# Three edits to an eight-core streaming encoder step: ring order of weight slots, place of the S5 factor request, and VectorE turning the band values

**Profiler page.** One profiled execution on the slowest core, in us unless ns is written; L12 is line 12 of the kernel. 1 busy time (PEld: TensorE's weight loads), 2 busy tenths in 40 slices (PEclk: granted clock), 3 DMA queues, 4 the chain that ended last, 5 costly groups with the idle time before them and its releaser, 6 DMA issues.

```text
span 711.9 us, 12648 instructions; the slowest of 8 cores (708.6 to 711.9 us)
## 1 busy us (share of the span) xinstructions
PE 696.8 (98%) x5337; PEld 675.4 (95%) x5337; DVE 350.4 (49%) x827; ACT 186.3 (26%) x330; POOL 170.5 (24%) x154
## 2 busy tenths in 40 slices
PE   7999999999999999999989999999999999999995
PEld 7899999999999999999989999999989999999995
DVE  3740293146698899996041356144373452333312
ACT  4787442132110111111103121021021201543223
POOL 1001273221223312412213123125145423000011
PEclk9999999999999999999999999999999999999998
DMA  8999523343524436473167943967839849999461
GB/s 237 328 328 308 166 90 115 124 139 84 148 83 136 131 121 175 144 200 122 37 193 234 229 124 116 279 167 238 237 110 284 232 162 285 312 336 333 128 207 67
DMA packets 49820, 133.40 MB, mean 187 GB/s; under 512 B 9252, under 2 KB 18340, under 8 KB 49220
## 3 DMA queue, kind: packets, MB, share of 16 engines
q1 hardware_dynamic: 37396, 112.63, 52.2%
q10 hardware_dynamic: 12368, 19.96, 8.8%
HBM read 118.95 MB, written 15.66 MB: 189 GB/s over the span
## 4 chain that ended last, share of the span: by engine, by line
PE 92%; DMA 4%; DVE 2%; SPq 1%; ACT 1%; POOL 0%; issue 0%; DVEq 0%; ACTq 0%
PE G L725 21%; PE G L742 17%; PE G L743 16%; PE G L744 16%; PE G L1127 8%; DMA wr<-w_all 3%; DMA Vt<-s_inputs 1%; PE X L943 1%; PE X L742 1%; DVE VT L1967 1%; PE X L853 1%; PE G L1142 1%; PE X L743 1%; PE X L744 1%; PE X L803 1%; PE X L1005 1%
## 5 line engine op out<-in xcount | busy, mean ns | idle before, releaser
L742 PE MATMUL G<-xhi,wparts 128*128 128x256 f32 (+2 forms) x784 | 251.9, 321 | 0.0
L743 PE MATMUL G<-xlo,wparts 128*128 128x256 f32 (+2 forms) x784 | 249.8, 319 | 0.0
L744 PE MATMUL G<-xhi,wparts 128*128 128x256 f32 (+2 forms) x784 | 249.1, 318 | 0.0
L742 PEld LDWEIGHTS G<-xhi,wparts 128*128 128x128 f32 x784 | 147.3, 188 | 1.9 <-issue 1.7
L744 PEld LDWEIGHTS G<-xhi,wparts 128*128 128x128 f32 x784 | 147.7, 188 | 0.0
L743 PEld LDWEIGHTS G<-xlo,wparts 128*128 128x128 f32 x784 | 147.4, 188 | 0.0
L643 POOL TENSOR_TENSOR wparts<-wr,wparts 128x1024 fp32r<-128x1024 f32 x33 | 82.1, 2489 | 244.5 <-ACT wparts L1218 244.5
L725 PE MATMUL G<-xs,wr 128*128 128x144 f32 (+1 forms) x928 | 118.7, 286 | 2.4 <-DMA wr<-w_all 2.4
L725 PEld LDWEIGHTS G<-xs,wr 128*128 128x128 f32 x928 | 116.1, 189 | 3.4 <-DMA wr<-w_all 3.1
L1218 ACT ACTIVATE wparts<-wr 128x1024 fp32r<-128x1024 f32 x36 | 38.1, 1059 | 137.6 <-PE G L744 132.4
L1967 DVE STREAM_TRANSPOSE VT<-Vt 32x256 f32<-32x256 f32 x64 | 27.9, 436 | 43.3 <-DMA Vt<-s_inputs 42.5
(11 more groups left out here) (405 smaller groups left out, 843.6 us busy)
## 6 DMA issues: line engine op xcount, KB each, us to landing
wr<-w_all SPq DMA_DIRECT2D x107, 512.0 KB, 6.6
w_mid<-w_all SPq DMA_DIRECT2D x28, 512.0 KB, 8.0
w_late<-w_all SPq DMA_DIRECT2D x16, 512.0 KB, 12.8
xt<-x_tok SPq DMA_DIRECT2D x9, 512.0 KB, 9.8
xraw<-x SPq DMA_DIRECT2D x7, 656.0 KB, 18.3
xraw<-x SPq DMA_DIRECT2D x7, 384.0 KB, 15.1
xs<-x_tok SPq DMA_DIRECT2D x5, 512.0 KB, 8.6
abias<-bias_p ACTq DMA_DIRECT2D x4, 640.0 KB, 10.8
```

What stands on the lines that cost most here:

```text
L742: mm(o, whi[:, kh, k % 8], xhi[r][:, k], start=(k == 0), stop=False)
L743: mm(o, whi[:, kh, k % 8], xlo[r][:, k], start=False, stop=False)
L744: return mm(o, wlo[:, kh, k % 8], xhi[r][:, k], start=False, stop=(k == KT - 1))
```

**Old kernel.**

- median of 3 runs: 713.78 us (712.78 to 713.85)
- the profiled execution, its slowest core's span: 713.96 us, 711.9 us
- granted clock, mean of each core: 0.996 to 0.998
- busy: TensorE, VectorE, ScalarE, GpSimd: 98%, 49%, 26%, 24%
- TensorE's wait for the turned S5 factors (L943, VectorE L1967): 1.1 us, once, at 526 us
- one value turn on TensorE (L989, 5 transposes), four in all: 0.55 us
- a 512 KB weight load in the chain, at 359.39 us: 5.05 us
- VectorE block transposes, mean: 32x224, 32x256: 0.403 us, 0.436 us
- VectorE's idle time ahead of the band scores of rounds 2 and 3 (L1993): 4.71 us, 5.98 us

**Task.**

```python
h = _rmsnorm(x, g)
(aq, ak, av, az, mq, mk, mv, mo, mz, mif, cb, cc, cx, cz, su, sz) = _split(h @ w_in)
ya = band attention(aq, ak, av)      # chunk of 64, 8 chunks back, 8 heads of 64, softmax(q k^T / 8 + bias) @ v
ym = sigmoid(mo) * mlstm(mq, mk, mv, gates(mif))
yc = cb * conv3(cc * cx)
ys = glu(gelu(s5(su)))               # 32 groups x 64 complex states
y = concat([silu(z) * yb for yb, z in ((ya, az), (ym, mz), (yc, cz), (ys, sz))])
x = x + y @ w_out
y_out = _rmsnorm(x, final_norm_g)    # beside the new K/V, mLSTM, convolution and S5 states
```

**Patch.** Three edits. (1) In the ring of weight slots, the 2 mid slots come first when they join, and no longer last. (2) ScalarE asks for the factors of S5 rounds 1, 2 and 3 ahead of the last light evacuation of ("av", 0), ("av", 1) and ("av", 2); before, it asked at the start of ("av", 1), ("av", 2) and ("ak", 3). The wait on `fo_done` goes with it. (3) The value blocks of the band attention are turned by VectorE, in 16 block transposes for each round into one of two buffers; before, TensorE turned them by 5 transposes into a bank of `X` and ScalarE copied them out.

The diff, without a hunk that drops the semaphore `av_mm`:

```diff
@@ -91,7 +91,7 @@
     turn, made = list(range(SLOTS)), []
     for q in range(len(HALVES)):
         if q == FIRST_MID:
-            turn += range(SLOTS, SLOTS + MID_SLOTS)
+            turn = list(range(SLOTS, SLOTS + MID_SLOTS)) + turn
         if q == FIRST_LATE:
             turn = list(range(SLOTS + MID_SLOTS, SLOTS + MID_SLOTS + LATE_SLOTS)) + turn
         made.append(turn[0])
@@ -334,7 +334,7 @@
 
         band_area = area(AREA[1], AREA[2])
         u_last = band_area("u_last", [128, 4, NO])
-        avn = band_area("avn", [128, 5, 128])
+        avn = [band_area(f"avn{n}", [128, 5, 128]) for n in range(2)]
         abias = [band_area(f"abias{n}", [128, 2, BAND_KEYS]) for n in range(2)]
         aS = band_area("aS", [128, 2, BAND_KEYS])
         aPT = band_area("aPT", [128, 2, BAND_KEYS])
@@ -978,31 +978,24 @@
                     last = mm(X[:, 2 + h, 0:128], q[head_rows(h), 0:OWN], ak[head_rows(h), i, 512:BAND_KEYS], start=True, stop=True)
                 last.then_inc(sc_mm, 1)
 
-            def band_values_turn(i):
-                pe.wait_ge(s_add, i + 1)
+            def band_turn(i):
+                pe.wait_ge(p_done, i + 1)
+                for h in range(2):
+                    for t in range(5):
+                        o = X[:, h, 128 * t:128 * t + 128] if t < 4 else X[:, 2 + h, 0:128]
+                        last = tr(o, aS[:, h, 128 * t:128 * t + 128], ident[:, :])
+                last.then_inc(pt_mm, 1)
+
+            def band_values(i):
+                pe.wait_ge(pt_done, i + 1)
+                pe.wait_ge(avn_done, i + 1)
                 if i == 1:
                     pe.wait_ge(so_done, 1)
                 elif i:
                     pe.wait_ge(ay_done, i)
                 for t in range(5):
-                    o = X[:, 4, 128 * t:128 * t + 128] if t < 4 else X[:, 2, 128:256]
-                    last = tr(o, av[:, i, 128 * t:128 * t + 128], ident[:, :])
-                last.then_inc(av_mm, 1)
-
-            def band_turn(i):
-                pe.wait_ge(p_done, i + 1)
-                pe.wait_ge(avn_done, i + 1)
-                for h in range(2):
-                    for t in range(5):
-                        o = X[:, h, 128 * t:128 * t + 128] if t < 4 else X[:, 2 + h, 0:128]
-                        last = tr(o, aS[:, h, 128 * t:128 * t + 128], ident[:, :])
-                last.then_inc(pt_mm, 1)
-
-            def band_values(i):
-                pe.wait_ge(pt_done, i + 1)
-                for t in range(5):
                     for h in range(2):
-                        last = mm(X[head_rows(h), 4, 0:128], avn[:, t, head_rows(h)], aPT[:, h, 128 * t:128 * t + 128],
+                        last = mm(X[head_rows(h), 4, 0:128], avn[i % 2][:, t, head_rows(h)], aPT[:, h, 128 * t:128 * t + 128],
                                   start=(t == 0), stop=(t == 4))
                 last.then_inc(o_mm, 1)
 
@@ -1104,7 +1097,7 @@
             light(("sz", 0))
             s5_outputs(3)
             light(("sz", 1), lambda: band_scores(0))
-            light(("sz", 2), lambda: band_values_turn(0))
+            light(("sz", 2))
             band_turn(0)
             light_half(("sz", 3), 0)
             band_values(0)
@@ -1174,16 +1167,12 @@
             first_halves(1)
             band_scores(1)
             for i in (1, 2):
-                first_halves(1)
-                band_values_turn(i)
-                first_halves(2)
+                first_halves(3)
                 band_turn(i)
                 first_halves(1)
                 band_scores(i + 1)
                 band_values(i)
-            first_halves(1)
-            band_values_turn(3)
-            first_halves(2)
+            first_halves(3)
             first_second_halves()
             for part in range(FIRST_HALVES + 1, len(OUT_PARTS)):
                 for n in range(len(OUT_PARTS[part][0])):
@@ -1348,11 +1337,6 @@
                 for h in range(2):
                     last = fn(aS[:, h], aS[:, h], ACT.Exp, bias=ast[:, h:h + 1], accum_out=ast[:, 2 + h:3 + h])
                 last.then_inc(e_done, 1)
-                act.wait_ge(av_mm, i + 1)
-                if i:
-                    act.wait_ge(o_mm, i)
-                fn(avn[:, 0:4].rearrange("p t n -> p (t n)"), X[:, 4], ACT.Copy)
-                fn(avn[:, 4], X[:, 2, 128:256], ACT.Copy).then_inc(avn_done, 1)
 
             def band_turned(i):
                 act.wait_ge(pt_mm, i + 1)
@@ -1481,12 +1465,10 @@
                     keep_pairs(3)
             keep_kernels(3)
             load_u8(0)
-            turns_before = {("av", 1): 1, ("av", 2): 2, ("ak", 3): 3}
+            turns_beside = {("av", 0): 1, ("av", 1): 2, ("av", 2): 3}
             gelu_beside = {("av", 1): 0, ("av", 2): 1, ("ak", 3): 2}
             for n, tile in enumerate(WITH_BAND):
                 after = WITH_BAND[n + 1] if n + 1 < len(WITH_BAND) else None
-                if tile in turns_before:
-                    load_turns(turns_before[tile])
                 if after:
                     high_w(after, 0)
                 if tile == ("av", 0):
@@ -1509,8 +1491,11 @@
                     s5_gelu(gelu_beside[tile])
                 if tile == ("ak", 0):
                     load_u8(1)
-                for beside in BESIDE[tile][1:]:
+                for beside in BESIDE[tile][1:-1]:
                     evac_light(beside)
+                if tile in turns_beside:
+                    load_turns(turns_beside[tile])
+                evac_light(BESIDE[tile][-1])
 
             evac_light(("sz", 0))
             store_heavy(WITH_BAND[-1])
@@ -1976,8 +1961,20 @@
                     s5_outputs_turn(f)
 
 
+            def values_turn(i):
+
+                dve.wait_ge(past_scaled, HEAVY_AT[("av", i)] + 1)
+                if i > 1:
+                    dve.wait_ge(o_mm, i - 1)
+                by_chunk = av[:, i, 0:BAND_KEYS].rearrange("p (c n) -> p c n", n=128)
+                for a in range(4):
+                    for b in range(4):
+                        last = v.transpose(avn[i % 2][32 * b:32 * b + 32, :, 32 * a:32 * a + 32], by_chunk[32 * a:32 * a + 32, :, 32 * b:32 * b + 32])
+                last.then_inc(avn_done, 1)
+
             dve.wait_ge(bank_full, BAND_USED)
             v.memset(qblk[:, :, :], 0.0).then_inc(qb_done, 1)
+            values_turn(0)
             dve.wait_ge(qb_done, 1)
             dve.wait_ge(evac_done, FIRST_SEGMENT[("sz", 0)])
             for a in range(2):
@@ -2021,6 +2018,7 @@
                 dve.wait_ge(ss_e, 1)
                 step(v.reciprocal(sst[:, 2:3], sst[:, 1:2]))
                 tsc(sS[:, :], sS[:, :], sst[:, 2:3], None, MUL).then_inc(ss_p, 1)
+                values_turn(1)
                 dve.wait_ge(sot_mm, 1)
                 o = X[:, 2, 0:128].rearrange("p (h n) -> p h n", h=4)
                 for a in range(2):
@@ -2059,6 +2057,8 @@
                 band_max(i)
                 out_sum(i - 1)
                 band_norm(i)
+                if i < 3:
+                    values_turn(i + 1)
             band_gate(3)
             for part in range(3, len(OUT_PARTS)):
                 out_sum(part)
```

More of the change, by code:

```diff
@@ L424, in encoder_program @@
         kd_out, tz_in, x5_mm, xs5_done, fo_done, y5_mm, y5_turned, gelu_done = (sem(n) for n in ("kd_out", "tz_in", "x5_mm", "xs5_done", "fo_done", "y5_mm", "y5_turned", "gelu_done"))
-        av_mm, avn_done, sc_mm, s_add, s_max, e_done, p_done = (sem(n) for n in ("av_mm", "avn_done", "sc_mm", "s_add", "s_max", "e_done", "p_done"))
+        avn_done, sc_mm, s_add, s_max, e_done, p_done = (sem(n) for n in ("avn_done", "sc_mm", "s_add", "s_max", "e_done", "p_done"))
         ab_in = [sem(f"ab_in{n}") for n in range(2)]
@@ L1002, in band_values @@
                 pe.wait_ge(pt_done, i + 1)
+                pe.wait_ge(avn_done, i + 1)
+                if i == 1:
+                    pe.wait_ge(so_done, 1)
+                elif i:
+                    pe.wait_ge(ay_done, i)
                 for t in range(5):
                     for h in range(2):
-                        last = mm(X[head_rows(h), 4, 0:128], avn[:, t, head_rows(h)], aPT[:, h, 128 * t:128 * t + 128],
+                        last = mm(X[head_rows(h), 4, 0:128], avn[i % 2][:, t, head_rows(h)], aPT[:, h, 128 * t:128 * t + 128],
                                   start=(t == 0), stop=(t == 4))
```

**Outcome.** Slower: a run takes 6.2% more time than it did.

The changed kernel took 761.09 us (median of 4 runs, 751.49 to 834.62) against 713.33 us before: 1.0625 times the time before, with a 95% interval of 1.0527 to 1.0722. It is clearly slower, and by more than the 727 to 749 us of the forecast.

What follows compares the result with a forecast made beforehand. TensorE, busy 98% of the span, was taken to bound the kernel. 713.8 + 26.5 (stops and held slots) - 5.7 (savings) + 1 (block transposes) = 735.6, plus 2 for the clock: 737.5 us, range 727 to 749.

Steps and rivals of the forecast that it cites:

- the clock, put at 2 us: All of the kernel: 2 us added for a granted clock that may fall in the long stops.
- The stops, sized 9 and 9 us: First light tile behind the heavy tile, rounds 1 and 2: TensorE starts 9 us late each, its bank not emptied.
- The slot held by the convolution, sized 7.5 us: Round 2, third light tile: held bank ("cz", 0) delays GpSimd's convolution, weight split and load; 7.5 us more.
- The same slot in round 1, put at 1 us: Round 1, weight slot of the third light tile: costs about 1 us.
- The savings, forecast at 5.7 us less 1 us: Weight waits 2.4, turned factors 1.1, value turns 2.2 us: at most 5.7 given back; VectorE's block transposes cost about 1.
- 2.4 were forecast from one core's waits: Ring of weight slots, mid slots first: at most the 2.4 us wait for weights is given back.
- 2.2 - 1 = 1.2 were forecast: Value turns: 4 x 0.55 = 2.2 us given back by TensorE; VectorE's block transposes cost about 1 us.
- The wait of 1.1 us for the turned factors: TensorE's wait for the turned factors: its 1.1 us counted as given back.
- The new wait for the scores: A 0.9 us wait for the scores, added in the 709.5 us forecast of the run without early requests.
- The forecast's 709.5 us for a bank that stops nothing: Strongest opposite case: TensorE has other work, the three savings stand alone, 709.5 us; faster given chance 0.06.
- 26.5 + 2 in the forecast: Early requests: stops and held slots together 26.5 us, plus 2 us for the granted clock.

Runs made afterwards that it cites:

- the kernel with the pause put back: Kernel before with ring order and early requests, no value turns by VectorE, plus a TensorE pause of about 2 us before light tile (aq, 1): 759.65 us, ratio 1.0624.

**Why the prediction was wrong in its size and right in its direction.**

**What decided: the early request for the S5 factors.** The forecast (which calls this the third edit; it is the second in the list) said that ScalarE would stand in front of a request which waits for an S5 round that TensorE makes possible only in the next tile, with a bank of G not emptied, so that TensorE stops at the first light tile. That is shown: ScalarE stood 25.22 us before the first such evacuation, and TensorE waited 5.7 and 6.1 us for the two banks. With only these requests put back where they were, the changed kernel took 709.17 us, 4.9 us less than the kernel before on the same chip. With the requests one tile later and all else as changed it took 708.88 us. With the early requests as the only edit the kernel before took 738.90 us on that chip, 24.8 us more. The early requests are the main cause: no kernel without them lost anything.

**The step that failed: the clock, put at 2 us, cost some 20 us more.** The forecast granted "2 us for a granted clock that may fall in the long stops". The clock did fall to 0.50 in the stops, and was back at 1.00 some 4 us after TensorE went on. What was not foreseen is a long stage at a third level, 0.81. It followed 2 to 6 us later on six cores of the profiled execution (cores 0 and 1 had theirs from 357 to 517 us), and on all eight of the changed kernel's second profiled execution. It lasted about 160 us, through stretches with TensorE 100% busy. Its price on core 5: from TensorE's S5 inputs of round 0 to the last group of four light tiles the kernel with the early requests alone took 602.57 - 427.93 = 174.6 us, that with the ring order too 620.54 - 426.79 = 193.8 us, although its waits for bank and load at the second stop were 2.5 us shorter (6.1 and 2.5 us, against 7.0 and 4.1). That is 19 us net and about 22 us for the stage itself. One kernel shows this price within single executions: with the ring order and the early request in round 1 alone, cores 0 and 1 kept a mean clock of 0.99 in two of five executions and took 714.2 to 715.5 us, while the other six, at 0.95, took 736.4 to 740.9 us. A group of three light tiles shows it directly: 12.03 us at clock 1.00, 14.46 us at 0.81.

The Trainium skill, page "TensorE: Matmul & The Clock Gate", section "What's actually happening", has the two states 4/8 and 8/8 of a 2.4 GHz clock; the readings of 0.50 (1.2 GHz) and 1.00 (2.4 GHz) here agree. Its section "Seeing it yourself" tells of a peak-current limiter that takes a die to 13/16 of the clock once three of its cores run dense matmuls. 13/16 is 0.8125, and the reading of 0.81 agrees; that it is this limiter, no run here shows. That all cores of a die are busy is not enough for it here: in the kernel before, eight cores ran at 1.00 with TensorE 98% busy. Nor did a die fall as a whole each time, since cores 0 and 1 of the profiled execution had 0.81 at 358 us while cores 2 and 3 had 1.00.

**The stops, sized 9 and 9 us, were 5.7 and 6.1 us.** The chain was right, a duration in it was not: VectorE's S5 round ended 11.8 us behind TensorE's inputs, and not 15.2 us as in the trace before. Two groups of small copies ran in 0.17 and 0.46 us in place of 1.51 and 2.56 us. The timeline of core 5 after the change:

```profile
437.29 0.17 DVE L1917 COPY xt<-xt 128x8 f32<-128x8 f32 x1
437.50 0.46 DVE L1920 COPY xt<-xt 64x128 f32<-64x128 f32 x2
```

and of core 1 in the kernel before, VectorE and then GpSimd:

```profile
441.46 1.51 DVE L1932 COPY xt<-xt 128x8 f32<-128x8 f32 x1
443.01 2.56 DVE L1935 COPY xt<-xt 64x128 f32<-64x128 f32 x2
...
441.37 1.57 POOL L657 TENSOR_TENSOR ak<-ak,Rb 128x656 f32<-128x656 f32 x1 [6.41 <-ACT ak L1265]
442.91 2.35 POOL L643 TENSOR_TENSOR wparts<-wr,wparts 128x1024 fp32r<-128x1024 f32 x1
```

There each group of copies ends just as a GpSimd operation does (at 442.94 and 445.26 us). After the change GpSimd was idle for 25.01 us, since it waited for the ScalarE that stood. The Trainium skill, page "SBUF — State Buffer", section "Who interferes with whom", states that a VectorE copy in a two-port mode and a GpSimd instruction exclude one another on a shared port pair, and that the one issued first blocks the other. The two traces agree in what they show: the copies lost 3.4 us with GpSimd at work and none without. The mode of these copies no trace shows. A stopped engine thus shortened the very round that the stop waited for.

**The slot held by the convolution, sized 7.5 us, cost 1.4 to 6.2 us, 2.8 us on core 5.** The chain of GpSimd's convolution, weight split and load came as forecast (7.7, 2.4 and 4.8 us). But TensorE reached the slot late, as its two light tiles ahead ran at 0.50 and 0.81. The same slot in round 1, put at 1 us, cost 0 to 0.9 us.

**The savings, forecast at 5.7 us less 1 us, were right in their sum, and less so in their parts.** With the requests one tile later, where nothing stops and the wait for the turned factors is gone too, the changed kernel gained 714.06 - 708.88 = 5.2 us, against 5.7 - 1 = 4.7 forecast. The ring order alone gained 3.8 us, where 2.4 were forecast from one core's waits. Turning the values on VectorE adds 1.1 us by the medians (710.23 to 709.17), which their intervals do not separate; 2.2 - 1 = 1.2 were forecast. The wait of 1.1 us for the turned factors gave 0.3 us (709.17 to 708.88), which can't be told from nothing. The new wait for the scores is 0.9 us, as forecast, and the block transpose took 0.335 us, against the estimate of 0.34. (The forecast's 709.5 us for a bank that stops nothing isn't its own sum: 713.8 - 5.7 + 1 is 709.1.)

**The sum by what was measured.** The early requests alone cost 738.90 - 714.06 = 24.8 us, against 26.5 + 2 in the forecast. That this is close is luck, two errors that met. On the slowest core the stops and the added waits for weights came to 5.7 + 7.0 + (7.9 - 2.4) = 18.2 us in place of 26.5. The rest, an estimate of some 7 us, is the short falls of the clock, put at 2 us; the three light tiles behind the first stop took 13.92 us in place of 11.83. With all three edits the sum is 713.3 + 24.8 + 19 less 3.8 and 1.1, about 752 us, and the profiled execution took 751.49. The median is 761.09 because in two of four executions a pair of cores took 6 to 9 us more than the slowest of the other six, at a mean clock of 0.93. The one trace with such a pair, of the kernel with the pause put back, has it at 0.81 until between 680 and 690 us, 70 us longer than the other cores.

**What stays open.** Why the clock goes to 0.81 is not shown. In every kernel with the early requests and the new ring order the long stage came on all eight cores of the profiled execution, and one stop was enough for it (740.14 us with the early request in round 1 only, against 710.23 without). With the ring order alone, and with the early requests alone, it did not come in four executions each. But these two were timed on one chip, on which no kernel with both edits is known to have run, and the early requests alone were timed on no other. On the chip of the second timing of all three edits the kernel before, too, had a mean clock of 0.88 to 0.95 on cores 4 to 7 in three of seven executions, without any of these stops; on the chip of the single edits, in none of seven. So the chip is a rival to the ring order as what makes the difference between 738.90 us and more than 750 us, and it is untested.

A fall to 0.50 is not enough either. Behind a pause of 2.2 us put back at 358 us five cores fell to 0.50, were back at 1.00 and stayed there for some 80 us, until the stop (that kernel took 759.65 us). Nor did a stop bring it on every core: cores 0 and 1 stayed out of it in two of five executions with one stop. The thought that cores which stop and go on at the same moment load the chip together is only argued. The inputs of round 0 begin 427.93 to 433.93 us after each core's own start with the early requests alone (seven of the cores within 2.2 us), 426.67 to 427.71 with the new order too, and 428.82 to 430.94 with the pause, which did not keep the stage away; how the starts of the cores lie to each other the traces don't tell. No kernel was run that sets the cores apart on purpose.

**What to carry to other kernels.**

An engine that works through a list in order must not be given a wait for something that is made later than another engine needs what stands behind that wait in the list; here moving a request by one tile was the difference between 0.993 and 1.056 times the time before (708.88 and 756.38 us, each on its own chip). Before moving a wait earlier, find the instruction that fulfils it in the timeline, and count what the waiting engine holds meanwhile: a bank, and through the bank the next engine and its weight slot. And price a stop on all cores with the clock after it: a kernel with one stop of 5.7 us took 30 us longer than one without (740.14 and 710.23 us, on two chips on which the kernel before took 713.87 and 714.06).

**What the runs showed that was not expected.**

- A granted clock of 0.81 that followed a stop of 5.7 us on all eight cores of a profiled execution and lasted about 160 us with TensorE busy; the same light tiles took 14.46 us in place of 12.03. It cost about 22 us: in two executions two cores stayed out of it and ended at 714 to 716 us, the others at 736 to 741.
- The cost of a stop was not the same each time: 24.8 us for the early requests alone (two stops), 30 us for one stop with the new ring order. Whether the ring order, which acts 80 us ahead of the stop, or the chip makes the difference is open.
- Small copies of VectorE took 1.51 us beside a GpSimd operation and 0.17 us without.
